# Prompt attention in two passes with keys on partitions, inside a hybrid decoder step on eight cores

## The chip, the cores and the metric

One Trainium2 chip, all 8 cores, one launch. Each core takes one role from its number. Core 0 computes the last 128 prompt tokens, core 2 the 384 before them, core 4 the first 512; cores 1, 5 and 6 compute the sample group; cores 3 and 7 stay idle. No core waits for another. The time is that of the slowest core, in microseconds (us). PE is the matmul engine (TensorE), DVE is VectorE, ACT is ScalarE, POOL is GpSimd, SP issues most DMAs.

## What is computed

A prompt of 1024 tokens passes one even layer (gated linear attention and multi-head latent attention, MLA, side by side) and one odd layer (a Griffin recurrence). The change touches MLA's prompt attention: 8 heads, queries and keys of 96 values, values of 64, causal, softmax over keys:

```
s = einsum('bqhd,bkhd->bhqk', qi, k)
s = where(kpos[None, :] <= qpos[:, None], s, -inf)
p = softmax(s, axis=-1)
o = einsum('bhqk,bkhd->bqhd', p, v)
```

The result is multiplied by a SiLU gate, joined with the linear attention's, and goes through the output projection. Everything is float32. A core must attend from all tokens up to its own last one, since the odd layer's recurrence needs them all: core 0 runs 1024 tokens through the even layer, core 2 runs 896, core 4 runs 512.

## The kernel before

`prompt_program` builds one role after the other: `norm_project_even`, `gla`, `mla_heads`, `prompt_attention`, `finish_even`, `recur_and_out`. Each is a block that ends for all engines before the next starts. Inside a block each engine runs the list of instructions in the order in which it is written; semaphores couple the engines. Nothing reorders them. Names in the profile carry `l_` for core 0.

Two kinds of matmul occur. An exact float32 matmul leaves two records in the trace. A rounded one (float32r) leaves one; where exactness is wanted from rounded operands, each operand is split into a rounded high half (an ACT copy, `split_high`, L191) and a low half (a subtraction, `split_low`, L196), and three matmuls are added up.

`mla_heads` makes, tile by tile of 128 tokens, queries and keys with features on partitions: `QT` and `KT` (96 x 8 heads x tokens) and values `VB` (tokens on partitions). For each tile DVE normalises and rotates, GpSimd makes the inverse roots (L92), PE turns the tiles, ACT copies them. At the end it already scores two units for attention.

`prompt_attention` goes by units: a tile `i` of 128 queries and one, two or four heads, so that a unit has at most 1024 score columns, in the order of `attention_units` (tiles 6, 7, then 5 down to 0). For each unit:
- PE: exact scores with queries on partitions (L924), in one of two PSUM pairs.
- DVE: adds the causal mask to the diagonal block (L933), takes the maxima (L934), negates them (L935).
- ACT: exponential with the maximum as bias and the sum accumulated (L1288).
- PE: turns the probabilities block by block with the identity (L1224); ACT (L1297) and DVE (L1334) copy them out of PSUM in turn.
- PE: values times turned probabilities, two heads side by side on the two halves of the array (L1241).
- DVE: reciprocals of the sums (L1327); GpSimd makes them diagonal matrices (L1269); PE multiplies these with ones (L1247), which spreads the reciprocals over partitions; DVE multiplies with the gate and the output (L1316, L1317).

PE runs, for unit n, the scores of n+1, then the turns of n, then the values of a group before. The gates `gbT` and the first output weights are loaded at the start; GpSimd splits one piece of weights on the way (L1275 and L196).

## Time and profile before

| | us |
|---|---|
| median of 3 runs | 883.49 (883.17 to 884.22) |
| the profiled execution | 886.29 |
| its span, core 0 | 884.4 |
| span of core 2, core 4 | 861.9, 598.7 |
| spans of the sample cores 1, 5, 6 | 616.2, 628.1, 639.6 |
| PE, DVE, ACT, POOL busy on core 0 | 796.3, 514.7, 408.0, 190.8 |

The span runs from the first to the last instruction of the slowest core. Busy times are those of one engine over the whole span and say nothing on which engine a stage waits for; the stages have to be read apart. Matmuls are pipelined, so the length of one record is longer than the spacing of two that follow each other: a price per matmul is read from the starts.

### The profile page before, as it was taken

The page shows a single profiled execution, that of the slowest core. Times are in us where ns is not written, and L with a number is a line of the kernel's source. Part 1 is how long each engine was busy: PE and PEld are TensorE (multiplying, and loading weights), DVE is VectorE, ACT ScalarE, POOL GpSimd, SP SyncE. Part 2 cuts the span into 40 slices and gives each one's busy share as a digit, 9 for nine tenths or more (in the row PEclk, how much of TensorE's full clock was granted, in tenths as well). Part 3 has the DMA queues.
Part 4 walks back from the last instruction along what each step waited for, and adds up shares of the span by engine and source line. Part 5 has one row for each costly group of instructions (what it writes and reads, how often), then busy time and mean ns, then how long its engine had stood idle before and what let it go on. Part 6 is the DMA issues. An engine that isn't in the chain of part 4 may idle for free. (4 is left out here: it accounts for less than half of the span.)

```text
span 884.4 us, 11507 instructions; the slowest of 8 cores (24.9 to 884.4 us)
## 1 busy us (share of the span) xinstructions
PE 796.3 (90%) x4444; PEld 630.9 (71%) x4444; DVE 514.7 (58%) x797; ACT 408.0 (46%) x635; POOL 190.8 (22%) x193
## 2 busy tenths in 40 slices
PE   4999999999996677997999998799998799898994
PEld 3878898667795556896666666578886588787751
DVE  5441302662202684997666666644325879999984
ACT  5540114772222442666544554434225167776772
POOL 2410000000002332343113222422000724345000
PEclk9999999999998676999999999989999999999997
DMA  8941314103116300000300000074222513112330
GB/s 275 297 83 35 90 45 134 48 26 99 62 62 237 110 7 21 19 13 11 133 1 1 2 1 1 3 237 143 76 73 84 139 49 95 48 48 84 132 119 28
DMA packets 57104, 70.08 MB, mean 79 GB/s; under 512 B 5058, under 2 KB 42322, under 8 KB 57042
## 3 DMA queue, kind: packets, MB, share of 16 engines
q1 hardware_dynamic: 52722, 62.25, 22.7%
q10 hardware_dynamic: 4320, 7.02, 2.1%
q8 instruction: 36, 0.59, 0.3%
q14 instruction: 26, 0.21, 0.1%
HBM read 56.26 MB, written 13.00 MB: 78 GB/s over the span
## 5 line engine op out<-in xcount | busy, mean ns | idle before, releaser
L496 PE MATMUL l_pz<-l_w_even_high,l_x_even_high 128*128 128x512 f32 (+2 forms) x256 | 95.1, 372 | 13.3 <-DVE l_w_even_low L196 11.8
L2740 PE MATMUL l_rg_u<-l_x_odd_high,l_rg_w_parts 128*128 128x512 f32 x320 | 101.2, 391 | 3.4 <-DVE l_x_odd_low L196 3.3
L496 PE MATMUL l_pz<-l_w_even_low,l_x_even_high 128*128 128x512 f32 (+2 forms) x256 | 92.9, 363 | 0.0
L496 PE MATMUL l_pz<-l_w_even_high,l_x_even_low 128*128 128x512 f32 (+2 forms) x256 | 92.7, 362 | 0.0
L924 PE MATMUL l_scores<-l_KT,l_QT 96*128 96x512 f32 (+3 forms) x192 | 74.3, 514 | 1.8 <-ACT l_KT L1070 1.8
L2740 PEld LDWEIGHTS l_rg_u<-l_x_odd_high,l_rg_w_parts 128*128 128x128 f32 x320 | 60.1, 188 | 17.2 <-DVE l_x_odd_low L196 4.5
L496 PEld LDWEIGHTS l_pz<-l_w_even_high,l_x_even_high 128*128 128x128 f32 x256 | 48.9, 191 | 23.0 <-DVE l_x_even_low L196 11.1
L1269 POOL TENSOR_SCALAR l_att_diag<-l_ident,l_att_rden 128x128 f32<-128x128 f32 x64 | 37.9, 605 | 118.5 <-DVE l_att_rden L1327 116.0
L2740 PE MATMUL l_rg_u<-l_x_odd_low,l_rg_w_parts 128*128 128x512 f32 x160 | 62.3, 390 | 0.0
L771 POOL TENSOR_TENSOR l_ga<-l_ga,l_out_norm 128x512 f32<-128x512 f32 x8 | 10.1, 1273 | 229.5 <-DMA l_cqk<-mid_l_cqk 229.5
L196 DVE TENSOR_TENSOR l_w_even_low<-l_w_even,l_w_even_high 128x512 fp32r<-128x512 f32 (+2 forms) x40 | 23.7, 620 | 57.8 <-ACT l_w_even_high L191 57.8
L1288 ACT ACTIVATE l_pr<-l_scores,l_score_maxima 128x896 f32<-128x896 f32 (+7 forms) x64 | 47.1, 739 | 20.8 <-DVE l_score_maxima L935 20.0
L496 PEld LDWEIGHTS l_pz<-l_w_even_high,l_x_even_low 128*128 128x128 f32 x256 | 48.9, 191 | 6.2
L496 PEld LDWEIGHTS l_pz<-l_w_even_low,l_x_even_high 128*128 128x128 f32 x256 | 49.1, 192 | 5.4
L924 PEld LDWEIGHTS l_scores<-l_KT,l_QT 96*128 96x128 f32 x192 | 32.3, 191 | 28.0 <-issue 26.6
L1297 ACT ACTIVATE l_prT<-l_att_pt 128x512 f32<-128x512 f32 x43 | 25.7, 598 | 53.8 <-PE l_att_pt L1224 53.8
L1224 PEld LDWEIGHTS l_att_pt<-l_ident,l_pr 128*128 128x128 f32 x288 | 33.9, 143 | 18.9 <-ACT l_pr L1288 11.4
L191 ACT ACTIVATE l_w_even_high<-l_w_even 128x512 fp32r<-128x512 f32 (+2 forms) x40 | 21.7, 571 | 53.6 <-PE l_pz L476 37.9
L934 DVE TENSOR_REDUCE l_score_maxima<-l_scores 128x1 f32<-128x896 f32 (+7 forms) x44 | 45.3, 1031 | 1.5
L1224 PE MATMUL l_att_pt<-l_ident,l_pr 128*128 128x128 f32 x288 | 40.0, 278 | 5.7 <-ACT l_pr L1288 5.7
L1241 PE MATMUL l_att_po<-l_prT,l_VB 128*64 128x128 f32 x576 | 41.1, 280 | 3.1 <-DVE l_big L1317 3.1
L476 PE MATMUL l_pz<-l_x_even_high,l_w_even_high 128*128 128x512 f32 x128 | 41.3, 404 | 2.5 <-DVE l_w_even_low L196 1.9
(269 smaller groups left out, 1812.0 us busy)
## 6 DMA issues: line engine op xcount, KB each, us to landing
l_w_even<-in_w_in_even SPq DMA_DIRECT2D x24, 256.0 KB, 3.7
l_out_w_raw<-in_w_in_odd SPq DMA_DIRECT2D x10, 512.0 KB, 5.2
l_out_w_raw<-in_w_out_even SPq DMA_DIRECT2D x8, 512.0 KB, 5.1
l_out_res<-in_x_p SPq DMA_DIRECT2D x8, 512.0 KB, 4.4
mid_l_x_mid<-l_out_y SPq DMA_DIRECT2D x8, 512.0 KB, 2.9
l_qm<-in_x_p SPq DMA_DIRECT2D x6, 512.0 KB, 8.7
l_cqk<-mid_l_cqk SPq DMA_DIRECT2D x8, 336.0 KB, 5.9
l_wu<-in_w_in_odd SPq DMA_DIRECT2D x5, 512.0 KB, 6.4
```

The costliest lines, as they stand in the source:

```text
L191: return act.activation(high, whole, ACT.Copy)
L196: return dve.tensor_tensor(low, whole, high.bitcast(F32), ALU.subtract)
L476: mm = pe.matmul(z[:, j, 0:n], w, x[:, k, t0:t0 + n], start=(k == 0 and part == 0), stop=(k == KC - 1 and part == 2))
L496: mm = pe.matmul(z[:, 0, 0:n], x[:, k, i * P:(i + 1) * P], w[:, m % PARTS, 0:n], start=(k == 0 and part == 0), stop=(k == KC - 1 and part ...
L924: mm = pe.matmul(scores_of(ps, i)[:, e, a:a + w], QT[:, h + e, i * P:(i + 1) * P], KT[:, h + e, a:a + w], start=True, stop=True)
L934: c.dve_steps(dve, dve.tensor_reduce(mx[:, at], scores, X, ALU.max))
L1224: mm = pe.transpose(pt[at % 2][:, b - lo, :], pr[:, n % 2, b * P:(b + 1) * P], c.ident[:, :])
L1241: mm = pe.matmul(out[w, p, :], VB[:, j, head * VD:(head + 1) * VD], prT[:, n % 4, b, :], start=(j == 0), stop=(j == i), skip_group_check=True)
L1269: last = pool.tensor_scalar(diag[:, g % 2, e, :], c.ident[:, :], rden[:, m:m + 1], None, ALU.mult)
L1288: ex = act.activation(pr[:, n % 2, e * L:(e + 1) * L], heads(n)[:, e, :], ACT.Exp, bias=mx[:, m:m + 1], accum_out=den[:, m:m + 1])
L1297: act.activation(prT[:, n % 4, lo:hi, :], pt[at % 2][:, 0:hi - lo, :], ACT.Copy).then_inc(kept_act, 1)
L2740: mm = pe.matmul(out, w[:, k, :], x[:, k, ts], start=(k == 0 and part == 0), stop=(k == KC - 1 and part == 2))
```

## The change

Attention goes by pairs of heads (4) and, within a pair, by chunks of 512 queries (two for core 0; 512 and 384 for core 2; one for core 4), in two passes.

- Pass one, `Pairs.score`: scores of the high halves alone, queries on partitions, one rounded matmul, the causal mask added by a further matmul of a rounded identity and the rounded mask. DVE takes the maxima (`biggest`). All units but the second of pair 0 go through one PSUM pair, `ps[0]`, each after the maxima of the one before; the first two are scored in `mla_heads`. `rows` turns a chunk's maxima into two rows in PSUM; ACT copies them, negated, into rows 96 and 97 of the high queries (`keep_rows`). The keys have ones and zeros in these two rows, so that the next matmul subtracts the maximum.
- Pass two, `score`: keys on partitions, 512 queries as columns, three rounded matmuls (four on the diagonal) into one of three PSUM banks. ACT's exponential (no bias, no sum) gives turned probabilities at once, so nothing is turned or copied. `value` multiplies them with the values, two heads side by side.
- Sums: DVE adds up the probability tiles of a chunk (`add`), PE spreads the sum with ones (`spread_sums`), DVE takes the reciprocal of 512 columns and multiplies with gate and output (`weigh`).
- High halves of pair 0, first chunk, are made by ACT in `mla_heads`, the others by ACT between the exponentials; low halves of pair 0 by DVE, of the later pairs by GpSimd.
- In `mla_heads` GpSimd starts with a memset and two copies for the extra rows. Gates come pair by pair. Buffers of the next stage are placed after attention; their loads stay where they were.

```diff
+AUG = QKD + 2
+PAIRS = HM // 2
...
+class Pairs:
...
+    def score(self, pe, k):
...
+        for i, e, out in self.blocks(k):
+            for a in range(0, (i + 1) * P, 512):
+                w = min(512, (i + 1) * P - a)
+                last = a + w == (i + 1) * P
+                mm = pe.matmul(out[:, a:a + w], q[0:QKD, e, i * P:(i + 1) * P], kk[0:QKD, e, a:a + w],
+                               start=True, stop=not last, skip_group_check=True)
+                if last:
+                    mm = pe.matmul(out[:, i * P:(i + 1) * P], self.ident_r[:, :], self.causal_r[:, :], start=False, stop=True,
+                                   skip_group_check=True)
...
+        for i in range(t0 // P, (t0 + n) // P):
+            mm = pe.matmul(self.ps[0][0:2, 0, i * P - t0:(i + 1) * P - t0], self.mx[:, g, i, :], self.ident_r[:, :],
+                           start=True, stop=True, skip_group_check=True)
...
+        return act.activation(self.high[g][0][QKD:AUG, :, t0:t0 + n], src, ACT.Copy, scale=-1.0)
...
             @block.gpsimd
             def _(pool):
+                pool.memset(pairs.QTl[QKD:AUG, :, :].bitcast(F32), 0.0).then_inc(extras, 1)
+                for e in range(2):
+                    one = c.ident[QKD:AUG, QKD + e:QKD + e + 1]
+                    row = over(one, 1, PAIRS).broadcast_to([2, PAIRS, c.seq])
+                    pool.wait_ge(extras, e + 1)
+                    pool.tensor_copy(KT[QKD:AUG, e::2, :], row).then_inc(extras, 1)
+                pool.wait_ge(extras, 3)
...
+                    if pairs.ahead and t == TILES - 2:
+                        act.wait_ge(causal_in, 16)
+                        act.activation(pairs.causal_r[:, :], causal[:, :], ACT.Copy)
+                        act.activation(pairs.ident_r[:, :], c.ident[:, :], ACT.Copy)
+                        act.wait_ge(extras, 3)
+                        act.wait_ge(KT_kept, t)
+                        pairs.make_high(act, 0, 0).then_inc(first_high, 1)
...
+                if pairs.ahead:
+                    dve.wait_ge(first_high, 1)
+                    pairs.make_low(dve, 0, 0)
+                for unit in range(pairs.ahead):
+                    dve.wait_ge(first_scored, unit + 1)
+                    pairs.biggest(dve, unit)
...
+                def screen(at):
+                    k = ordered[at]
+                    if at:
+                        if pairs.is_rows(ordered[at - 1]):
+                            pe.wait_ge(rows_kept, rows_until[at])
+                        else:
+                            pe.wait_ge(maxed, scores_until[at])
...
+                def score(n, e):
...
+                    pe.matmul(out, k[:, e, ks], q[:, e, qs], start=True, stop=False, skip_group_check=True)
+                    pe.matmul(out, k[:, e, ks], ql[:, qs], start=False, stop=False, skip_group_check=True)
+                    mm = pe.matmul(out, kl[:, ks], q[:, e, qs], start=False, stop=not diag, skip_group_check=True)
+                    if diag:
+                        mm = pe.matmul(out[:, 0:P], pairs.causal_r[:, :], pairs.ident_r[:, :], start=False, stop=True,
+                                       skip_group_check=True)
...
+                for n in range(N + 2):
+                    todo = list(range(at, at + len(maxima_at[n]))) if n < N else []
+                    at += len(todo)
                     if n < N:
-                        turn(n)
+                        score(n, 0)
+                        if len(todo) > 1:
+                            screen(todo.pop(0))
+                        score(n, 1)
+                    if todo:
+                        screen(todo.pop(0))
+                    if 1 <= n <= N:
+                        value(n - 1)
+                    for left in todo:
+                        screen(left)
+                    if n - 2 in ends:
+                        spread_sums(ends.index(n - 2))
...
+                for g, ch in low_order:
+                    pool.wait_ge(high_made, high_order.index((g, ch)) + 1)
+                    pairs.make_low(pool, g, ch).then_inc(low_by_pool, 1)
...
+                def weigh(m):
...
+                    dve.reciprocal(out, dn[:, 0:n]).then_inc(inverted, 1)
+                    dve.wait_ge(inverted, m + 1)
+                    dve.wait_ge(gates_in[g % 2], 16 * (g // 2 + 1))
+                    step(dve, dve.tensor_tensor(out, out, gates[:, g % 2, t0:t0 + n], ALU.mult))
+                    dve.tensor_tensor(big[:, 4 + g, t0:t0 + n], po[:, m % 2, 0:n], out, ALU.mult).then_inc(weighed, 1)
...
                 for n in range(N + 3):
                     if n < N:
+                        for k in maxima_at[n]:
+                            if not pairs.is_rows(k):
+                                biggest(at)
+                            at += 1
+                        if n == 1 and two:
+                            lows(0, 1)
+                    if 1 <= n <= N:
+                        add(n - 1)
+                    if n - 3 in ends:
+                        weigh(ends.index(n - 3))
```

PE in attention, before: the scores of one unit (tile 6, one head), the turns of the unit before it, the values and spread sums of a pair of heads. `l_scores` are score banks, `l_att_pt` takes the turned blocks, `l_att_po` the values:

```order
L924 MATMUL l_scores0<-l_KT,l_QT 128x512
L924 MATMUL l_scores0<-l_KT,l_QT 128x384
L1224 MATMUL l_att_pt0<-l_ident,l_pr 128x128 x4
L1224 MATMUL l_att_pt1<-l_ident,l_pr 128x128 x3
L1241 MATMUL l_att_po1<-l_prT,l_VB 64x128 x8
L1247 MATMUL l_att_po1<-l_att_diag,l_ones 64x128 x2
```

The same engine now, one step of pair 1, second chunk (512 queries, one tile of keys, both heads). L1355 to L1357 are pass two, L948 and L951 a unit of pass one for the next pair, L1372 the values of the step before:

```order
L1355 MATMUL l_scores1<-l_pair_high1 128x512
L1356 MATMUL l_scores1<-l_QT_low,l_pair_high1 128x512
L1357 MATMUL l_scores1<-l_pair_high1,l_KT_low 128x512
L948 MATMUL l_scores0<-l_pair_high0 128x512
L951 MATMUL l_scores0<-l_causal_rounded,l_ident_rounded 128x128
L948 MATMUL l_scores0<-l_pair_high0 128x512
L951 MATMUL l_scores0<-l_causal_rounded,l_ident_rounded 128x128
L1372 MATMUL l_att_po<-l_pT,l_VB 64x512 x2
```

The turns have gone, each score tile takes three matmuls, and the units of pass one stand between the scores and the values of a step.

DVE before, one unit of attention and one group's output (names as above; `l_den` holds sums, `l_att_gr` the gates times reciprocals):

```order
L933 TENSOR_TENSOR l_scores0<-l_scores0,l_causal 128x128
L934 TENSOR_REDUCE l_score_maxima<-l_scores0 128x1
L935 TENSOR_SCALAR l_score_maxima<-l_score_maxima 128x1
L1327 RECIPROCAL l_att_rden<-l_den 128x1
L1334 COPY l_prT<-l_att_pt1 128x384
L1316 TENSOR_TENSOR l_att_gr<-l_att_po0,l_gbT 128x128
L1317 TENSOR_TENSOR l_big<-l_att_po0,l_att_gr 128x128
```

DVE now, in a pair's second chunk, where the first chunk's output falls due (`l_att_total` holds the running sums, `l_att_dn` the spread ones, `l_pT` the probabilities):

```order
L970 TENSOR_REDUCE l_score_maxima<-l_scores0 128x2 x2
L1487 TENSOR_TENSOR l_att_total<-l_att_total,l_pT 128x2x128
L975 TENSOR_REDUCE l_score_maxima<-l_scores0 128x2 x2
L1483 TENSOR_TENSOR l_att_total<-l_pT 128x1024
L1495 RECIPROCAL l_att_gr<-l_att_dn 128x512
L1498 TENSOR_TENSOR l_att_gr<-l_att_gr,l_att_gates 128x512
L1499 TENSOR_TENSOR l_big<-l_att_po,l_att_gr 128x512
L1487 TENSOR_TENSOR l_att_total<-l_att_total,l_pT 128x1024
```

Every step now has an add of the probabilities beside its maxima, and a chunk's output is one block of three instructions of 512 columns, behind the add and ahead of the next unit's maxima.

GpSimd before, at the end of `gla` and the start of `mla_heads` (`l_rqk` holds the sums of squares of queries and keys):

```order
L92 TENSOR_TENSOR l_gla_r4<-l_gla_r4,l_mhalf 128x4
L687 UNCONDITIONAL_BRANCH
L127 ISA x2
L1049 UNCONDITIONAL_BRANCH
L92 TENSOR_TENSOR l_rqk<-l_rqk,l_mhalf 128x8 x16
```

GpSimd at the same place now (`l_QT_low` are the low halves of the queries):

```order
L92 TENSOR_TENSOR l_gla_r4<-l_gla_r4,l_mhalf 128x4
L687 UNCONDITIONAL_BRANCH
L127 ISA x2
L1120 UNCONDITIONAL_BRANCH
L1122 MEMSET l_QT_low 2x8192
L1127 COPY l_KT<-l_ident 2x4x1024 x2
L92 TENSOR_TENSOR l_rqk<-l_rqk,l_mhalf 128x8 x16
```

The memset and the two copies now stand ahead of the sixteen roots of the tiles.

## Rows read from the trace of the kernel before

**Rows 1.** Spans and granted clock of the two cores that end last.

```profile
core 0: 884.4 us, clock 0.954
...
core 2: 861.9 us, clock 0.947
```

**Rows 2.** Busy time by stretch, core 0: length, then busy us (instructions) of each engine.

```profile
core 0: us, PE busy (x) PEld busy (x) DVE busy (x) ACT busy (x) POOL busy (x), PEclk, DMA share, GB/s
336.60:417.40 80.80, 74.07 (x416) 65.05 (x416) 66.39 (x127) 45.96 (x66) 27.92 (x16) 0.94 0.04 15
417.40:573.70 156.30, 147.26 (x1176) 101.78 (x1176) 101.53 (x270) 76.54 (x171) 41.20 (x66) 0.99 0.06 21
573.70:884.40 310.70, 278.00 (x1244) 219.84 (x1244) 218.00 (x209) 163.71 (x191) 78.22 (x56) 0.96 0.31 96
```

**Rows 3.** Waits of attention, core 0: who waited for whom, us in total, times, longest.

```profile
ACT l_pr L1288 <- DVE l_score_maxima L935: 20.0, 38, 1.1
```

**Rows 4.** PE in order of time, one wide step of attention: start, us, instruction.

```profile
429.70 1.77 PE L924 MATMUL l_scores<-l_KT,l_QT 96*128 96x512 f32 x4
431.30 0.93 PE L1224 MATMUL l_att_pt<-l_ident,l_pr 128*128 128x128 f32 x7
432.16 0.88 PE L1241 MATMUL l_att_po<-l_prT,l_VB 128*64 128x128 f32 x12
432.97 0.70 PE L924 MATMUL l_scores<-l_KT,l_QT 96*128 96x512 f32 x1
```

**Rows 5.** PE in order of time, rounded operands of 512 columns, start and us.

```profile
640.24 0.63 PE L2823 MATMUL l_out_py<-l_out_w_low,l_out_x_high 128*128 128x512 f32 x2
640.71 0.61 PE L2823 MATMUL l_out_py<-l_out_w_high,l_out_x_low 128*128 128x512 f32 x2
```

**Rows 6.** The same of core 4, rounded operands of 256 columns.

```profile
352.58 0.28 PE L2740 MATMUL e_rg_u<-e_x_odd_high,e_rg_w_parts 128*128 128x256 f32 x1
352.70 0.28 PE L2740 MATMUL e_rg_u<-e_x_odd_low,e_rg_w_parts 128*128 128x256 f32 x1
```

**Rows 7.** Weight loads of exact 128-column scores, core 0, in order of time.

```profile
560.00 0.97 PEld L924 LDWEIGHTS l_scores<-l_KT,l_QT 96*128 96x128 f32 x8 [0.17 <-issue]
```

**Rows 8.** Groups by shape, 400 to 650 us: count, busy us, mean ns, idle before.

```profile
L934 DVE TENSOR_REDUCE l_score_maxima<-l_scores 128x1 f32<-128x1024 f32 x8 | 9.8, 1225 | 0.3
...
L196 DVE TENSOR_TENSOR l_out_w_low<-l_out_w_raw,l_out_w_high 128x1024 fp32r<-128x1024 f32 x7 | 8.5, 1224 | 5.4 <-ACT l_out_w_high L191 5.4
L191 ACT ACTIVATE l_out_x_high<-l_big 128x1024 fp32r<-128x1024 f32 x8 | 8.4, 1056 | 34.5 <-PE l_out_py L2823 29.2 <-PEq L1202 5.3
...
L1288 ACT ACTIVATE l_pr<-l_scores,l_score_maxima 128x512 f32<-128x512 f32 x8 | 5.4, 683 | 3.0 <-DVE l_score_maxima L935 3.0
...
L196 POOL TENSOR_TENSOR l_out_w_ahead_low<-l_out_w_raw,l_out_w_ahead_high 128x1024 fp32r<-128x1024 f32 x1 | 2.4, 2357 | 0.1
...
L934 DVE TENSOR_REDUCE l_score_maxima<-l_scores 128x4 f32<-128x512 f32 x2 | 1.4, 691 | 0.1
...
L1275 POOL CAST l_out_w_ahead_high<-l_out_w_raw 128x1024 fp32r<-128x1024 f32 x1 | 1.0, 1037 | 0.0
...
L1327 DVE RECIPROCAL l_att_rden<-l_den 128x4 f32<-128x4 f32 x4 | 0.7, 172 | 0.7 <-ACT l_pr L1288 0.7
```

**Rows 9.** The reciprocal of ten elements, by its line: min, median, max ns.

```profile
L2925 DVE RECIPROCAL l_rg_t<-l_rg_t x1: 217/217/217, 689.5 to 689.5; 128x10 f32<-128x10 f32 x1
```

**Rows 10.** Order of time behind attention: a DVE product beside a GpSimd subtraction.

```profile
758.02 3.22 POOL L196 TENSOR_TENSOR l_rg_w_parts<-l_wu,l_rg_w_parts 128x1024 fp32r<-128x1024 f32 x1
...
758.95 3.38 DVE L3277 TENSOR_TENSOR l_rg_b<-l_rg_b,l_rg_i 128x1024 f32<-128x1024 f32 x1
```

**Rows 11.** Order of time in the stretch ahead: GpSimd's first root and its reader.

```profile
350.00 1.64 POOL L92 TENSOR_TENSOR l_rqk<-l_rqk,l_mhalf 128x8 f32<-128x8 f32 x1 [16.93 <-DVE l_rqk L1123]
...
352.77 0.96 DVE L1129 TENSOR_TENSOR l_q<-l_q,l_rqk 128x768 f32<-128x768 f32 x1
```

**Rows 12.** Order of time at the end of attention, DVE.

```profile
572.99 0.42 DVE L1317 TENSOR_TENSOR l_big<-l_att_po,l_att_gr 128x256 f32<-128x256 f32 x1
```

## What was predicted, before the changed kernel ran

> **What bounds the kernel now.** I read the spans of the cores first. Core 0 (the last 128 prompt tokens, so the whole prompt of 1024) ends last, at 884.4 us; core 2 is next at 861.9 [rows 1]. Both run the changed code, core 2 with 896 tokens, so core 0 stays the one that counts unless it gains over 22 us alone. Then the stretches of core 0 [rows 2]: up-projection of queries and keys (336.6 to 417.4), attention (417.4 to 573.7, that is 156.3 us) and all behind it. The change touches the first two. In attention the matmul engine (PE) is busy 147.3 of 156.3 us at a granted clock of 0.99, VectorE (DVE) 101.5, ScalarE 76.5, GpSimd 41.2. The stretch is PE-bound: the longest chained wait of another engine, exponentials behind maxima, is 20.0 us in 38 waits [rows 3] and lies beside PE work. Only about 9 us is PE idle. In the stretch ahead DVE is the fullest where PE is waited for (66.4 of 80.8 us).
>
> So the question is PE time for the two ways of computing, and whether another engine fills up.
>
> **PE in attention, before.** One wide step holds scores of 512+384 columns, 7 transposes, 3 pairs of value matmuls [rows 4]. Scores start at 429.70, transposes at 431.30: 1.60 us for 896 columns, 1.79 ns a column. The 7 transposes take 0.86 us, 0.96 ns a column. The value matmuls (two heads side by side, each half the array) take 0.81 us for 384 columns, 2.1 ns a column with the hand-over. A head has 36 blocks of 128 = 4608 columns, eight heads 36,864. Scores 66, transposes 35, values (18,432 columns for pairs of heads) 39, sums (32 pairs of 128) 7: 147 us, as the busy row says.
>
> **PE, after.** Rounded operands run in one pass: 0.47 us for two of 512 columns, so 0.23 each, and 0.12 for 256 columns [rows 5, 6]; 384 I put between, at 0.175. For 128 columns no row of rounded operands exists. The nearest is the weight loads of 128-column scores: eight in 0.97 us, 0.11 apart [rows 7]; I take 0.115.
> Pass one (maxima from high halves): 48 matmuls of 512 columns (11.0), 16 of 384 (2.8), 16 of 256 (1.9), and 16 + 64 causal + 32 that turn the maxima into rows, of 128 columns (12.9): 28.6 us.
> Pass two (keys on partitions, three matmuls a tile): 144 of 512 (33.1), 48 of 384 (8.4), 48 of 256 (5.8), 48 + 64 causal of 128 (12.9): 60.2 us.
> Values: 18,432 columns at about 1.7 ns, 31, plus 48 hand-overs to half-array matmuls and back. Each is 0.81 less 384 x 1.7 = 0.16 us on one side and some 0.1 on the other: 0.3, so 14. Sums: 8 pairs of 512, 7.
> Total 141 us against 147. The transposes (35) go, but 66 us of exact scores come back as 89 us of two kinds. The gain on PE is only 6 us.
>
> **DVE, after.** Maxima: the same 36,864 elements; a reduce of 1024 takes 1.225 us, of 512 0.691 [rows 8]. Per pair of heads 11.5 us, four pairs 46, less 2 taken by the two units scored early: 44. The causal adds, the copies of turned probabilities and small steps go. New are the running sums: per pair of heads a copy and adds of 768, 512, 256, four of 1024, 768, 512, 256 elements, at the 1.224 us of 1024 [rows 8] 9.3 us, in all 37. New too is a reciprocal of 512 elements per pair and half of the prompt, 8 in all. The profile has 4 elements in 0.172 us [rows 8] and 10 in 0.217 [rows 9], 7.5 ns an element: 3.8 us each; with two products of 0.69 it makes 5.2 us, 8 times 42. Bounds for one: 0.7 us (as a product) to 4.0 (the slope on top of the 4-element row). The low halves of pair 0, second half: 2.4. DVE comes to 125 us of 156 instead of 101.
> The trace's slope is 7.5 ns an element. 
>
> **ScalarE.** 96 exponentials of at most 0.683 us, 7 pairs of rounding copies of 1.056 [rows 8] (15), 8 copies of maxima rows (8): under 90 us, and the accumulator reads go. It is hidden except where a copy of rows stands ahead of a chunk's first scores (about 0.7 us, seven times, in the coupling below).
>
> **GpSimd.** Six times two low halves, each a 1024-element subtraction as the 2.357 us one, plus one weight split of 1.037 + 2.357 [rows 8]: 32 us, none of it itself on the path. But DVE's adds read two SBUF tensors, and the rows after attention show what GpSimd's subtraction does to them: DVE's product of 1.22 us takes 3.38 beside it, and GpSimd's own 3.22 instead of 2.36 [rows 10]. Fourteen such GpSimd instructions, of which I let half cost DVE 1.2 us: 8 us of DVE, of which 3 reach PE.
>
> **How they couple.** The maxima units share one PSUM bank pair: PE scores a unit only when DVE has reduced the one before. Wide steps need 1.4 (scores) + 1.15 (values) + 0.5 (a unit) = 3.05 us of PE and 1.1 + 1.2 = 2.3 of DVE: PE leads. But three places are DVE's:
> 1. Start: last unit of pair 0, its reduce 1.2, maxima rows 0.4, ScalarE's copy 1.06, first scores 0.7, semaphores: 4 us before the first exponential.
> 2. Pair 0, first chunk: eight units of the second chunk plus its low halves inside four short steps. Each link is 0.5 PE + 1.02 DVE + about 0.3 of hand-over: 8 x 1.85 + 2.4 + 1.5 = 19 us, where PE has 12 us of work: +7.
> 3. Each later pair, short steps: PE 11.1, DVE 11.3 us with the reciprocal block in them, plus the waits for rows: 2 us each, three pairs, +6.
> Tail: after the last scores come exponentials 0.7, the last add 0.4, sums 0.9, reciprocal 3.8, two products 1.4, hand-overs: 8 us, of which PE's work is 1.5; +6.5. Before, DVE's last product starts at 572.99 [rows 12] and the same tail is inside the 9 idle us.
> Sum: 141 + 4 + 7 + 6 + 3 + 6.5 = 167.5; I round down to 165 since the last pair has no units to interleave and lets DVE catch up. Against 156.3 it is +9.
>
> **The stretch ahead of it.** GpSimd starts with a memset of 2 x 8192 and two copies of 4096 elements a partition. By the cast's 1.0 ns an element [rows 8] that is 16.6 us; at half that for the memset 12.4. Its first root was asked for at 350.00 after 16.93 idle us, of which some 13.4 lie in this block [rows 11]. DVE needs that root at 352.77, about 1.1 us of slack: a delay of 0 to 2.5 us, I take 1.5. ScalarE gets 2.8 us more near the end (two rounding copies of 128, two of 1024), of which 1 shows, and DVE's last work (two low halves, two units: 4.5 us) replaces 3.2: +1.3. Together +4, between 0.5 and 7.
>
> **The forecast.** The profiled execution took 886.3 us (span 884.4), 2.8 above the median. 886.3 + 9 + 4 = 899.3; against the median 883.5 that is 896.5, **897 us**. Its own range is 889 to 906. Behind attention the same work follows at the same pace.
>
> **Rivals.**
> A, PE stays the only bound, and DVE's work hides: start 3, first chunk 3, tail 5 on 141 = 152, -4; the stretch ahead +1: 880. For it: DVE has 31 us of room on average and the reciprocals stand behind the reduce of their step. Against it: the serial first chunk is in the code. Chance 0.17.
> B, narrow rounded matmuls don't run in one pass. Between 256 and 128 columns the trace has no row. If the 192 matmuls of 128 columns with wide weights took two more passes' worth, as the exact ones with 0.22 for both halves (two loads at 0.11), +0.107 each: +20 us, 917. For it: nothing seen but the gap in the rows. Chance 0.12.
> C, shared access of DVE and GpSimd decides. DVE's add is held until GpSimd's instruction ends, in all fourteen rather than half, at up to 2.4 us, and the reciprocal block falls behind it; from the point where DVE's total passes PE's 141 us each further us counts. 125 + 14 x 2 = 153 of DVE, with the start and tail 12 and half the coupling 6: 171 + hold-ups of the single bank, 175 to 178; with the stretch ahead 908 us. For it: rows 10. Chance 0.2.
> The Trainium skill ("SBUF — State Buffer", the section on who interferes with whom) says the same of a VectorE instruction with two SBUF inputs and a GpSimd one that reads SBUF: the second to issue is fully blocked. By that rule alone C holds wherever they meet; the one pair of rows agrees.
> D, gains and losses cancel: within 0.2%, 0.05. That the change does not do what it says: the maxima come from rounded operands, which shifts exponents and not times; no case of its own.
>
> **How the numbers follow.** Forecast 0.46, A 0.17, B 0.12, C 0.20, D 0.05. About 0.2% (1.8 us) is what a measurement here can tell from no change. Faster by more: 0.17, mostly A. Within: 0.05. Slower: 0.78. The range reaches into A (882) and past C into B (919).
>
> **What would show it.** In the profile after: PE's busy time in attention near 141 us with 25 us idle or more; reciprocals of 512 elements near 3.8 us; 128-column rounded matmuls about 0.115 apart; the first four steps after the start taking 19 us; adds of 1024 elements at 1.22, some stretched to 2.4 or more beside GpSimd's low halves; DVE near 130 us; GpSimd's first root later than before. It is wrong if attention is shorter than 156 us, if the reciprocals are under 1 us, or if anything behind attention moves.

## The result, and the profile after

The changed kernel takes 929.5 us (median of four runs, 927.0 to 937.4) against 883.9 of the kernel before on the same chip: a ratio of 1.053 (95% interval 1.046 to 1.059). That is slower, as forecast, but by 46 us, where 14 were forecast and the range ended at 919. The profiled execution took 927.0 us with a span of 924.5, 40.1 over that of the kernel before (884.4).

Core 0 still ends last. First its three stretches, cut where [rows 2] cut them (length, then busy us and instructions of each engine, PE's granted clock, DMA):

```profile
334.00:416.30 82.30, 74.02 (x420) 66.46 (x420) 68.66 (x126) 48.22 (x70) 41.35 (x19) 0.92 0.04 14
416.30:612.40 196.10, 162.71 (x756) 102.47 (x756) 128.28 (x115) 68.24 (x118) 34.28 (x14) 0.84 0.05 17
612.40:924.50 312.10, 281.84 (x1244) 223.65 (x1244) 217.34 (x209) 163.66 (x191) 76.49 (x56) 0.95 0.31 96
```

Up-projection takes 82.3 us (80.8 before) and ends 1.1 us earlier than before, at 416.3. All behind attention takes 312.1 (310.7). Attention takes 196.1 us where it took 156.3: 39.8 of the 40.1 us of the span's difference lie there. The granted clock in it is 0.84; [rows 2] had 0.99.

The same view by the pieces of attention: pair of heads 0 to 3, each with a short chunk of queries (4 steps of keys) and a long one (8 steps). The rows are the start, pair 0 short and long, pair 1 short and long, pair 2 long, pair 3 long with the tail.

```profile
416.30:420.40 4.10, 1.47 (x8) 0.90 (x8) 1.23 (x1) 3.01 (x3) 0.00 (x0) 0.74 0.66 210
420.40:447.10 26.70, 19.75 (x72) 13.93 (x73) 17.36 (x13) 6.39 (x11) 8.51 (x4) 0.63 0.12 47
447.10:482.90 35.80, 31.65 (x127) 20.02 (x127) 19.39 (x19) 11.17 (x19) 5.31 (x3) 0.73 0.00 0
482.90:494.60 11.70, 10.97 (x67) 7.27 (x65) 7.19 (x9) 6.26 (x11) 1.58 (x1) 1.00 0.00 1
494.60:527.20 32.60, 26.44 (x127) 16.65 (x127) 23.93 (x22) 11.18 (x19) 8.64 (x4) 0.90 0.05 17
...
538.90:574.60 35.70, 29.63 (x127) 18.14 (x127) 23.86 (x22) 11.18 (x19) 8.62 (x4) 0.81 0.05 15
...
586.30:612.40 26.10, 20.96 (x100) 10.99 (x100) 20.93 (x18) 8.28 (x16) 0.00 (x0) 0.94 0.00 1
```

The short chunks of pairs 1 to 3 are alike (one stands), 11.7 us at a clock of 1.00, PE 94% busy. What is long is the first chunk (26.7) and the three long chunks that hold units of pass one for the next pair, called screening here (35.8, 32.6, 35.7). In these the clock is 0.63, 0.73, 0.90 and 0.81, and DVE is never busy for more than three quarters of the time. PE is busy for 74% to 88% of it, at less than its full clock. So neither PE nor DVE is full there. The waits of attention say who stands for whom (us in total, times, longest):

```profile
DVE l_score_maxima L977 <- PE l_scores L951: 39.0, 28, 4.4
...
PE l_scores L948 <- DVE l_score_maxima L977: 14.1, 5, 4.2
...
PE l_scores L948 <- DVE l_score_maxima L970: 3.9, 2, 2.0
```

DVE waits 39 us for the scores of screening units, and PE waits 14.1 us in five turns for their reduce: each waits for the other across the one bank pair. Three of the five turns are of 4.1 us, one in each long chunk with screening; before them, in pairs 1 and 2, stands one of 2.0. One turn of 4.16, in order of time. DVE first:

```profile
508.33 3.35 DVE L1495 RECIPROCAL l_att_gr<-l_att_dn 128x512 f32<-128x512 f32 x1
511.72 1.80 DVE L1498 TENSOR_TENSOR l_att_gr<-l_att_gr,l_att_gates 128x512 f32<-128x512 f32 x1
513.56 0.69 DVE L1499 TENSOR_TENSOR l_big<-l_att_po,l_att_gr 128x512 f32<-128x512 f32 x1
514.17 1.22 DVE L1487 TENSOR_TENSOR l_att_total<-l_att_total,l_pT 128x1024 f32<-128x1024 f32 x1
515.30 0.82 DVE L977 TENSOR_REDUCE l_score_maxima<-l_scores 128x1 fp32r<-128x640 f32 x1
```

and PE, with the idle time before a row in brackets:

```profile
508.72 1.08 PE L1372 MATMUL l_att_po<-l_pT,l_VB 128*64 128x512 f32 x4
...
510.06 0.40 PE L1356 MATMUL l_scores<-l_QT_low,l_pair_high 98*128 98x512 f32 x1
...
510.93 0.28 PE L951 MATMUL l_scores<-l_causal_rounded,l_ident_rounded 128*128 128x128 f32 x1
...
516.17 0.90 PE L948 MATMUL l_scores<-l_pair_high 96*128 96x512 f32 x2 [4.16 <-DVE l_score_maxima L977]
...
517.22 1.98 PE L1372 MATMUL l_att_po<-l_pT,l_VB 128*64 128x512 f32 x4
...
519.61 0.52 PE L1356 MATMUL l_scores<-l_QT_low,l_pair_high 98*128 98x384 f32 x1
```

The unit whose reduce stands at 515.30 was scored by 511.2. DVE first does what was written ahead of it: the reciprocal of pair 1's short chunk, two products and an add, 7 us. The first product takes 1.80 us, 0.69 where GpSimd is idle. PE stands for 4.16 us. Then the value matmuls take 1.98 us that took 1.08 before the wait, and the starts of 384 columns are 0.32 apart where those of 512 were 0.23: the lower clock level, 1.2 instead of 2.4 GHz, until about 520.7.

In the first chunk DVE is stretched as well. GpSimd's and DVE's rows there:

```profile
438.51 2.36 POOL L196 TENSOR_TENSOR l_KT_low<-l_KT,l_pair_high 98x1024 fp32r<-98x1024 f32 x1 [29.04 <-ACT l_pair_high L191]
440.83 2.38 POOL L196 TENSOR_TENSOR l_QT_low<-l_QT,l_pair_high 96x1024 fp32r<-96x1024 f32 x1
443.17 1.76 POOL L1415 CAST l_out_w_ahead_high<-l_out_w_raw 128x1024 fp32r<-128x1024 f32 x1
445.00 2.35 POOL L196 TENSOR_TENSOR l_out_w_ahead_low<-l_out_w_raw,l_out_w_ahead_high 128x1024 fp32r<-128x1024 f32 x1
```

```profile
438.89 2.13 DVE L1482 COPY l_att_total<-l_pT 128x256 f32<-128x256 f32 x1
440.94 3.09 DVE L1483 TENSOR_TENSOR l_att_total<-l_pT 128x768 f32<-128x768 f32 x1
443.95 1.21 DVE L977 TENSOR_REDUCE l_score_maxima<-l_scores 128x1 fp32r<-128x1024 f32 x1
445.09 2.81 DVE L1487 TENSOR_TENSOR l_att_total<-l_att_total,l_pT 128x512 f32<-128x512 f32 x1
```

The copy of 256 elements takes 2.13 us (0.28 in a later chunk), the adds of 768 and 512 take 3.09 and 2.81 (0.95 and 0.68). Each ends about its own time after the end of the GpSimd subtraction beside it: for the copy, 440.87 + 0.28 is 441.15, and it ends at 441.02. The reduce at 443.95, which reads PSUM alone, keeps its 1.21 us beside GpSimd's cast. The Trainium skill ("SBUF — State Buffer", the section on who interferes with whom) says that a VectorE instruction with two SBUF inputs contends with a GpSimd one that reads SBUF, that one in a mode with both ports, as a copy can be, contends too, and that the later to issue is blocked until the first has ended. The trace agrees for all three.

### The profile page after: what moved, and what is told of

It is laid out like the page before. It is cut to its first block and busy times, and to the rows that moved or that the text cites. A ratio compares the mean times of both kernels' runs of the same rounds, so it can differ in the third digit from the quotient of the medians.

```text
span 924.5 us, 10327 instructions; the slowest of 8 cores (23.6 to 924.5 us)
## 1 busy us (share of the span) xinstructions
PE 814.4 (88%) x4028; PEld 636.4 (69%) x4028; DVE 542.1 (59%) x642; ACT 401.8 (43%) x586; POOL 196.2 (21%) x144
## 5 line engine op out<-in xcount | busy, mean ns | idle before, releaser
L2935 PEld LDWEIGHTS l_rg_u<-l_x_odd_high,l_rg_w_parts 128*128 128x128 f32 x320 | 60.7, 190 | 16.8 <-DVE l_x_odd_low L196 4.0
L1435 ACT ACTIVATE l_pT<-l_scores 128x512 f32<-128x512 f32 (+3 forms) x64 | 31.3, 490 | 90.2 <-PE l_scores L1359 59.6
L977 DVE TENSOR_REDUCE l_score_maxima<-l_scores 128x1 fp32r<-128x640 f32 (+3 forms) x32 | 32.8, 1024 | 39.0 <-PE l_scores L951 39.0
L1372 PE MATMUL l_att_po<-l_pT,l_VB 128*64 128x512 f32 (+3 forms) x192 | 47.4, 578 | 0.2 <-DVE l_big L1499 0.2
L196 POOL TENSOR_TENSOR l_KT_low<-l_KT,l_pair_high 98x1024 fp32r<-98x1024 f32 x6 | 16.2, 2708 | 116.2 <-ACT l_pair_high L191 116.2
L476 PE MATMUL l_pz<-l_x_even_high,l_w_even_low 128*128 128x512 f32 x128 | 40.4, 397 | 0.0
L476 PE MATMUL l_pz<-l_x_even_low,l_w_even_high 128*128 128x512 f32 x128 | 40.3, 396 | 0.0
L3449 DVE SCALAR_TENSOR_TENSOR l_rg_xc<-l_up,l_rg_vecs,l_rg_xc 128x1024 f32<-128x1024 f32 x30 | 39.1, 1303 | 1.1
L612 ACT ACTIVATE l_even_out<-l_pz,l_norm_ri 128x400 f32<-128x400 f32 (+2 forms) x24 | 14.2, 594 | 56.0 <-PE l_pz L496 55.9
L948 PE MATMUL l_scores<-l_pair_high 96*128 96x512 f32 (+3 forms) x72 | 24.1, 408 | 16.3 <-DVE l_score_maxima L977 12.4
```

The costliest lines, as they stand in the source:

```text
L196: return dve.tensor_tensor(low, whole, high.bitcast(F32), ALU.subtract)
L476: mm = pe.matmul(z[:, j, 0:n], w, x[:, k, t0:t0 + n], start=(k == 0 and part == 0), stop=(k == KC - 1 and part == 2))
L612: act.activation(dst, z[:, 0, 0:w], ACT.Silu if b == GA else ACT.Copy, scale=ri[:, i:i + 1])\
L948: mm = pe.matmul(out[:, a:a + w], q[0:QKD, e, i * P:(i + 1) * P], kk[0:QKD, e, a:a + w], start=True, stop=not last, skip_group_check=True)
L977: return dve.tensor_reduce(self.mx[:, g, what[0], what[1]:what[1] + 1], at, X, ALU.max)
L1372: mm = pe.matmul(po[half, m % 2, off:off + w], VB[:, j, head * VD:(head + 1) * VD], pT[:, n % 4, e, 0:w], start=(j == 0), stop=(n in ends) ...
```

## The experiments

Three theories, and later a fourth. **W**: PE waits for a DVE block, and comes back at the lower clock level. **D**: DVE is held by GpSimd. **K**: the clock falls with the kind of matmuls, whatever they wait for. **S**: in the first chunk the single bank pair makes a chain. Times are compared with the 929.5 (927.0 in its profiled execution) of the changed kernel, and lengths are core 0's, from one profiled execution each. The runs lie on several chips, on which the kernel before took 883.7 to 885.1 us, so a difference of 2 us between two of them tells nothing. The windows are always the same pieces.

**Copies for the reciprocals.** The division is left out: the output is multiplied by the sums.

```
-  dve.reciprocal(out, dn[:, 0:n]).then_inc(inverted, 1)
+  dve.tensor_copy(out, dn[:, 0:n]).then_inc(inverted, 1)
```

> Left out: the division. The eight reciprocals of 512 elements become copies of the same 512, so the attention output is multiplied by the sums instead. Theory W (VectorE's block of reciprocal, product and product stands in order ahead of a maxima reduce for which TensorE waits, and TensorE comes back from each such wait at the lower of its two clock levels): the reciprocal of 3.35 us becomes some 0.6, the three waits of 4.1 us of the matmul engine fall to about 1.4, the granted clock behind them stays up, the tail is 2.7 us shorter; in all -14 us (range -9 to -20) from the 927 of the changed kernel, near 913. Theory D (VectorE held by GpSimd's subtractions decides): the product of 1.80 us beside GpSimd stays, adds stay stretched, only the tail and a little more comes back, -3 to -6. Theory K (the clock falls with the kind of matmuls, whatever they wait for): -8 from the waits alone, the granted clock of each stretch stays as it was (0.64, 0.74, 0.90, 0.81).

Measured 920.0 us. Attention is 190.6, 5.5 shorter. In the windows of this kernel:

```profile
493.50:526.80 33.30, 28.94 (x127) 18.27 (x127) 22.13 (x21) 11.19 (x19) 9.46 (x4) 0.85 0.06 16
...
583.30:606.20 22.90, 20.65 (x100) 11.02 (x100) 13.07 (x17) 8.29 (x16) 0.00 (x0) 1.00 0.00 1
```

Only the tail is shorter as expected (26.1 to 22.9), and one long chunk by 2.6; the other is 0.7 longer at a clock of 0.85 instead of 0.90. W's number of 14 was missed, and by this run alone K fits as well (8 us, clocks about as they were). The three waits fell from 4.1 to 3.3 us and not to 1.4, and the clock did not come back. DVE's rows say why they fell so little:

```profile
506.25 0.68 DVE L1495 COPY l_att_gr<-l_att_dn 128x512 f32<-128x512 f32 x1
506.96 2.16 DVE L1498 TENSOR_TENSOR l_att_gr<-l_att_gr,l_att_gates 128x512 f32<-128x512 f32 x1
...
509.77 2.66 DVE L1487 TENSOR_TENSOR l_att_total<-l_att_total,l_pT 128x1024 f32<-128x1024 f32 x1
```

The block starts its product earlier beside GpSimd's two subtractions (505.82 to 511.34), and product and add take 2.16 and 2.66 us for 1.80 and 1.22. Of the 2.7 us that the copy saves, 1.8 go there: W and D act on the same wait.

**Matmuls without use where PE waits.** `fill(n)` issues n rounded matmuls of 512 columns into the bank of the sums; `late_fill` marks the three units behind the reciprocals.

```
+FILLS, LATE = 3, 12
...
+                    if two and at <= len(before) + 8:
+                        fill(12 if at == len(before) + 8 else FILLS)
+                    if two and at in late_fill:
+                        pe.wait_ge(inverted, late_fill[at])
+                        fill(LATE, units[k][0])
...
+                    if two and n == 0 and e == 0:
+                        fill(4)
```

> Added: matmuls without use, 512 columns of rounded operands into the bank of the sums, where TensorE would wait: 4 and 3 at the start, 3 ahead of each of pair 0's second-chunk units, 12 ahead of its maxima rows, 12 in each of the three 4.1 us waits behind the reciprocals; 78 in all, 18 us of matmul time at 0.23 each. Nothing is taken out. Theory W (the lower clock comes from the waits): the granted clock of the first chunk of pair 0 rises from 0.64 to 0.85 or more, that of the second from 0.74, and behind the filled waits the matmuls keep 0.23 per 512 columns; what the clock costs (some 22 us over the stretch) comes back to a large part, what the fillers delay is some 8: total -5 to -14. Theory K (the clock goes with the kind of matmuls): the clocks stay within 0.05 of what they were, and the time grows by 8 to 18 us. Theory D says nothing on the clock: VectorE decides, so +-3.

Measured 923.3, 6.2 less. The rows of the first two chunks:

```profile
421.80:445.40 23.60, 20.99 (x109) 15.41 (x109) 16.85 (x13) 6.40 (x11) 8.44 (x4) 1.00 0.10 42
445.40:480.00 34.60, 33.22 (x140) 21.31 (x140) 19.70 (x19) 11.18 (x19) 5.52 (x3) 0.80 0.00 0
```

The first chunk now has its clock at 1.00 (0.63 before), with the same work plus 37 fillers. This tells against K. But the chunk takes 23.6 us for 26.7: at the full clock it is still far from the 12 us that its own matmuls need (e7_all, below). So the lower level was real there, yet it explains 3.1 us and not the length. In the long chunks the fillers gave no clear gain: pair 0's is 1.2 shorter (34.6), pair 1's 3.9 longer (36.5, clock 0.81) and pair 2's 3.6 shorter (32.1, clock 0.95).

**No low halves by GpSimd.** Those of pairs 1 to 3 are left out; pass two reads pair 0's in their place.

```
-  ql, kl = pairs.QTl[:, head, :], pairs.KTl[:, head, :]
+  ql, kl = pairs.QTl[:, e, :], pairs.KTl[:, e, :]
-  pairs.make_low(pool, g, ch).then_inc(low_by_pool, 1)
+  pool.sem_inc(low_by_pool, 1)
```

> Left out: the low halves of pairs 1 to 3 (twelve subtractions of GpSimd, 30 us); pass two reads pair 0's in their place, with the same number of matmuls. GpSimd's split of one weight block stays. Theory D (shared access of VectorE and GpSimd decides): the stretched VectorE operations beside them (2.13, 3.09, 2.81 and the products of 1.80) go back to 0.28, 0.95, 0.68 and 0.7: 6 us in pair 0's first chunk and 1.1 in each of six blocks, 12 to 16 us in all. Theory W: the products inside the three blocks get 1.1 shorter each, 3.3 us with the clock 5; part of pair 0's stretched operations stays because the weight split moves there: -4 to -8. Theory K: -3 to -6, clocks unchanged.

Measured 921.8. The first chunk takes 23.1 for 26.7. Of the long ones pair 0's is 1.1 longer (36.9, clock 0.69), pair 1's the same, pair 2's 3.1 shorter (32.6, clock 0.84 for 0.81). Attention is 5.7 shorter in all. D's 12 to 16 was missed, W's 4 to 8 holds. So D is a part, and most of it in one place. GpSimd's split of a weight block stays here and still holds two instructions of the first chunk.

**Reciprocals in four pieces.** In each step the maxima reduce and the add come first, then two pieces of 128 columns; the products a step later.

```
+                    ins = dve.reciprocal(gr[:, m % 2, lo:hi], dn[:, lo:hi])
...
                     if n - 3 in ends:
-                        weigh(ends.index(n - 3))
+                        m = ends.index(n - 3)
+                        for piece in range(PIECES if n == N + 2 else 2):
+                            invert(m, piece)
...
+                    if n - 4 in ends:
+                        invert(ends.index(n - 4), 2)
+                        invert(ends.index(n - 4), 3)
+                    if n - 5 in ends:
+                        weigh(ends.index(n - 5))
```

> Same work in another order: each reciprocal of 512 is made as four of 128 columns, two a step, with a step's maxima reduce and add between, and the products one step later; only the last stays in one piece. Theory W (it is the block in front of the awaited reduce that costs, not VectorE's sum of work): the three waits of 4.1 us become some 1 to 2, the clock behind them stays up: -8 to -14 us against the changed kernel. Rival, VectorE's total of work bounds the stretch: no change, or +1 to +2 for 21 more instructions. Theory D: products that no longer stand beside GpSimd's subtractions save up to 1.1 each, -3 to -6.

Measured 918.1, 11.4 less and within W's 8 to 14.

```profile
494.70:523.70 29.00, 25.88 (x127) 16.30 (x127) 22.46 (x27) 11.18 (x19) 10.02 (x4) 0.94 0.05 19
```

```profile
513.17 0.61 PE L949 MATMUL l_scores<-l_pair_high 96*128 96x512 f32 x2 [2.14 <-DVE l_score_maxima L978]
```

Two long chunks fall from 32.6 and 35.7 to 29.0, with nearly the same sum of DVE work (22.5 for 23.9 us). The wait is 2.14 instead of 4.16. The next run has 29.0 for both again. So it is the block in front of the awaited reduce that counts, not DVE's total. Pair 0's long chunk stays (36.2 at a clock of 0.69), though its wait fell to 2.12 too; the level is already low as it begins (its first score matmul takes 0.76 us, 0.47 in the later pairs).

**Also GpSimd later.** Its first low halves and weight split wait for the adds of the first chunk.

```
+  if two and (g, ch) == (1, 0):
+      pool.wait_ge(added, added_until[start[0, 1]])
```

> The split reciprocals of e4_split, and GpSimd's first low halves (pair 1, first chunk) and its weight split behind them start only when VectorE has made the adds of pair 0's first chunk. Nothing is left out. Theory D (shared access): the adds of 2.13, 3.09 and 2.81 us there go back to 0.28, 0.95 and 0.68, and the first chunk shrinks from 26.7 by 5 to 6 us; total near 912. Theory S (the first chunk is a chain screen, reduce, screen, reduce through one bank pair, so the adds count only where they stand in it): 3 to 4 us, as with the low halves left out (26.7 to 23.1). Theory W adds nothing here: the clock of that chunk stays at 0.63 since the waits stay.

Measured 907.6 (904.6 to 913.0; the trace is that of 913.0). The first chunk takes 22.6 at a clock of 0.65, pair 0's long chunk 33.8 instead of 36.2. The copy and the adds of the first chunk are back at 0.28, 0.95 and 0.68. Taking away the contention whole is worth 4.1 us there, nearer to S's 3 to 4 than to D's 5 to 6.

**Two bank pairs in the first chunk.** Alone, on the changed kernel: pair 0's eight units of the second chunk alternate between the old bank pair and two banks that stand unused until then.

```
+  po_dn = c.ps(ctx, "att_po", [P, 3, 512])
+  po, dn, pairs.alt = po_dn[:, 0:2, :], po_dn[:, 2, :], po_dn[:, 1:3, :]
...
-  pe.wait_ge(maxed, scores_until[at])
+  doubled = two and units[k][0] == 0 and not pairs.is_rows(k)
+  pe.wait_ge(maxed, scores_until[at - doubled])
```

> The changed kernel with one thing different: pair 0's eight second-chunk screening units alternate between two bank pairs (the second is made of banks that stand unused until then), so TensorE can score a unit while VectorE reduces the one before. Theory S (single-bank chain sets the first chunk): 26.7 us fall to 19 to 22, VectorE's own work there being 17.4, and the granted clock rises since TensorE waits less; total -5 to -8 against 927 with what the clock gives behind it. Theory D (VectorE's stretched operations decide): 0 to -2, since the 17.4 us and their order stay. Theory that the lower clock alone decides: 0 to -3, as filling showed (26.7 to 23.6 with the clock at 1.00).

Measured 922.9.

```profile
419.80:439.20 19.40, 17.62 (x72) 12.85 (x72) 12.88 (x13) 6.28 (x11) 3.73 (x2) 0.68 0.15 58
...
534.30:571.90 37.60, 31.46 (x128) 19.11 (x128) 23.97 (x22) 11.18 (x19) 8.63 (x4) 0.77 0.04 14
```

The first chunk falls by 7.3 us to 19.4, at a clock of 0.68, where S said 19 to 22. But not all of this is S's. The expectation took DVE's own 17.4 us there as fixed, and they fell to 12.9:

```profile
435.20 0.28 DVE L1487 COPY l_att_total<-l_pT 128x256 f32<-128x256 f32 x1
435.39 0.95 DVE L1488 TENSOR_TENSOR l_att_total<-l_pT 128x768 f32<-128x768 f32 x1
```

DVE came to its copy and first add just before GpSimd's first subtraction (435.47) and was not held. Up to the seventh reduce the chunk took 14.3 us, 17.4 in the changed kernel: 3.1 from the second bank pair. From there to its end it took 5.1 us for 9.4, and e5_split_later, with one bank pair and GpSimd later, took 5.2. So 3.1 us are the chain's own as far as these rows show, and 4.2 are the contention that e5_split_later also took away. Two later chunks, which the edit does not touch, got 3.1 (35.7) and 1.9 us longer at lower clocks (0.81 and 0.77 for 0.90 and 0.81). Where the low level falls differs between executions or with what ran before; one trace each does not say which. So a change of 2 or 3 us in one long chunk of one trace is not evidence by itself.

**All of it.** Split reciprocals, two bank pairs, GpSimd later, the low halves of pair 0's second chunk by GpSimd, 14 fillers at the start.

```
+                if two:
+                    fill(6)
                 for at in range(len(before)):
                     screen(at)
+                if two:
+                    fill(8)
...
-                for g, ch in low_order:
+                for g, ch in [(0, 1)] * two + low_order:
...
-                        if n == 1 and two:
-                            lows(0, 1)
```

> Everything together, nothing left out: split reciprocals, alternating bank pairs in the first chunk, the low halves of pair 0's second chunk by GpSimd at once and those of pair 1 after the adds, and 14 matmuls without use while TensorE waits at the start. If waits and clock are the whole surplus over the plain sum of work (165 forecast, 196 measured): first chunk 16 to 19 us at a clock over 0.9, second chunk from 35.8 to 27 to 29, the others 29.0 as with split reciprocals: attention 166 to 174, total 895 to 904. If something else holds the stretch (VectorE's sum of 128 us, in-order coupling not named yet): attention over 178, total over 906. In no case under the 883.5 of before.

Measured 900.0. Then the same with the value matmuls between two units of one step (the diff is that of the next experiment):

> e7_all, and in a step with two screening units the value matmuls of the step before stand between them, not behind both. In e4_split TensorE waited 2.14 us for the reduce of the first of two units of 640 columns while value matmuls of 1 us stood ready behind. Theory W: the wait falls to 1.1 or less in each of three long chunks, and the lower clock behind it (3.4 us each) may go: -3 to -8 against e7_all. Rival (VectorE's sum decides): the wait moves to the next unit, 0 to -1.

Measured 898.2 (ratio to the kernel before 1.014, 1.007 to 1.020), 1.8 less, where 3 to 8 were expected. One row of e7_all, then two of e8_all_value:

```profile
422.80:436.60 13.80, 11.96 (x73) 8.83 (x72) 9.49 (x11) 6.28 (x11) 1.08 (x1) 1.00 0.08 31
```

```profile
437.50:468.70 31.20, 29.67 (x128) 18.95 (x128) 17.85 (x21) 11.17 (x19) 14.07 (x6) 0.81 0.00 1
...
480.40:507.30 26.90, 24.39 (x128) 15.54 (x128) 22.26 (x27) 11.18 (x19) 9.95 (x4) 1.00 0.07 20
```

The first chunk, 26.7 in the changed kernel, takes 13.8 at a clock of 1.00. The effects on it, each counted once as an estimate from these runs, are 3.1 (clock), 4.1 (GpSimd), 3.1 (second bank pair) and 2.4 for DVE's two low halves that GpSimd now makes: 12.7, and 12.9 came. In e8_all_value the long chunks of pairs 1 and 2 take 26.9 at 1.00 (29.0 and 30.6 in e7_all), with waits of 1.1 us instead of 2.1, but the first chunk and pair 0's long one got 1.1 and 1.6 longer at lower clocks. Attention is 170.7 and 167.6 us. That 167.6 is the forecast's sum of 167.5 is in part luck: the first chunk takes 14.9 where 19 were put, and the long chunks with the last take 111.7 where 105.5 were.

**The value matmuls alone**, on the changed kernel:

```
+  several = len(todo) > 1
...
-  if todo:
+  if todo and not several:
       screen(todo.pop(0))
   if 1 <= n <= N:
       value(n - 1)
```

> The changed kernel with one thing different: in a step with two screening units the value matmuls of the step before stand ahead of the second unit instead of behind it. The wait of 4.1 us for VectorE's block is the longest of its kind, and 1.08 us of value matmuls move into it: theory W says each of three waits is 1.1 to 2 us shorter, with the clock behind it -3 to -7 in all against 927. Rival (VectorE's sum of 128 us decides): 0 to -1, since VectorE does the same in the same order.

Measured 929.7: nothing, where 3 to 7 us were expected. PE's rows at the same place as above:

```profile
511.70 1.08 PE L1372 MATMUL l_att_po<-l_pT,l_VB 128*64 128x512 f32 x4
515.94 0.56 PE L948 MATMUL l_scores<-l_pair_high 96*128 96x512 f32 x2 [3.16 <-DVE l_score_maxima L977]
...
516.71 0.52 PE L1356 MATMUL l_scores<-l_QT_low,l_pair_high 98*128 98x384 f32 x1
```

The value matmuls (1.08) moved into the wait, which is 3.16 instead of 4.16. But the low level, which in the changed kernel stood at the first matmul behind the wait, now starts after it (512 columns at 515.94 still take 0.56 for two, where 0.90 stood; 384 at 516.71 take 0.32 each) and so lies wholly on work. The chunk takes 32.5 us for 32.6, and the three long ones with screening are 1.3 us shorter together. In this trace more than that is lost elsewhere: the first chunk takes 27.6 at a clock of 0.50, and from the end of pair 2's long chunk a whole stretch stayed low:

```profile
561.00:573.60 12.60, 12.60 (x44) 8.33 (x43) 6.58 (x7) 2.30 (x6) 0.00 (x0) 0.50 0.01 1
573.60:585.00 11.40, 11.40 (x36) 7.49 (x34) 3.43 (x5) 2.17 (x4) 0.00 (x0) 0.51 0.00 0
```

PE is busy without a gap here and its clock is 0.50 for 24 us. Why it did not rise is open; pair 3's short chunk, in which it ends, took 16.8 us instead of 11.7. Whether the other two executions (929.0 and 931.6) had this stretch, no trace shows.

**Fillers in the waits of e8_all_value**, 11 of them ahead of pair 0's second chunk, measured twice; the rows are of the second:

```
+                    at_rows = two and units[k][0:3] == (0, "rows", 1)
+                    if at_rows:
+                        pe.wait_ge(exped, 6)
+                        fill(6, third)
...
+                        if at_rows:
+                            fill(5, third)
```

> e8_all_value, and 11 more matmuls without use (512 columns, into the third score bank) while TensorE waits for the last maxima of pair 0's second chunk and for ScalarE's copy of the rows: 6 ahead of the rows, 5 behind. The waits themselves stay. There the clock fell in e8_all_value (0.81 in the second chunk, 31.2 us against 26.9 of the same chunk of pairs 1 and 2 at 1.00). Theory W (the level is lost in these waits and only the level makes the difference): the second chunk runs at 0.97 or more and takes 27 to 28 us, attention 163 to 165, total -3 to -4, near 894. Rival (something else is special in pair 0's second chunk, as GpSimd's low halves and weight split there, 14 us of it): the clock rises but the chunk stays over 30, total +-1. Rival K: neither clock nor time moves, +1 for the fillers.

> The kernel of e9_wait_fill once more, for a trace of it (11 matmuls without use in the waits ahead of pair 0's second chunk). Its times were 896 to 898, about 1 under e8_all_value, so either the second chunk's clock did not rise or it rose and the time went elsewhere. Theory W: the second chunk at 0.97 or more takes 27 to 28 us (31.2 at 0.81 in e8_all_value). Rival (GpSimd's 14 us of low halves and weight split lie there and hold it): the clock rises and it still takes 30 or more. Rival (a wait further on sets the clock again): clock under 0.9 in this chunk.

Measured 897.2 and 896.2.

```profile
437.60:467.40 29.80, 26.91 (x127) 17.50 (x127) 19.64 (x21) 11.17 (x19) 14.68 (x6) 0.89 0.00 1
```

The chunk starts at the full level now, but has a clock of 0.89 and takes 29.8 (31.2 before, 27 to 28 expected): a wait of 2.88 us lies in it, where e8_all_value had 1.11. An add of 1024 takes 2.96 beside GpSimd's subtraction for the weight split and another 1.73 beside one for the low halves, which were put there to free the first chunk. W missed again, and the rival of a clock under 0.9 by a wait further on holds. The chunk is 1.4 us shorter, and 2.9 are left over pairs 1 and 2; that GpSimd makes them is argued from these rows, no run took it away. The whole times of e8_all_value and of these two, 1.014, 1.013 and 1.015 of the kernel before, can't be told apart.

**The same with copies for the reciprocals**, so with the division left out.

> The same with copies in place of the divisions (left out: the division, so the output is multiplied by the sums). VectorE's work falls from 115 to some 93 us. If TensorE alone bounds attention once waits and clock are gone, only the tail gets shorter: the last four reciprocals of 128 columns (0.88 each by e4_split) become four copies of some 0.2: -2.7 us, and the other chunks keep their length within 0.5 us. If VectorE's sum still counts, the long chunks fall from 26.9 by 1 us or more each: -6 or more in all.

Measured 887.1: 9 us less, and 1.005 of the kernel before (1.001 to 1.008).

```profile
475.80:501.10 25.30, 24.11 (x127) 15.62 (x127) 20.25 (x26) 11.18 (x19) 10.04 (x4) 1.00 0.07 21
...
549.90:573.00 23.10, 20.65 (x100) 11.01 (x100) 13.35 (x24) 8.28 (x16) 0.00 (x0) 1.00 0.00 0
```

The tail gives 3.6, the long chunks 1.5 to 2.6 each: the second case, DVE still counts there. In e1_copy the same edit had moved the long chunks by -2.6 to +0.7. The division costs this design some 9 us, and without it and with everything mended it would draw nearly level. No version that computes the outputs beat the kernel before; the lowest time is that of e12_wait_fill_again at 1.015 (1.011 to 1.018).

## Why the prediction was wrong

The direction held, and the start, the first chunk and the tail cost time for the reasons given. But the place that it called free of DVE, the long chunks, cost most, so the size missed for a wrong mechanism there. Its own steps in order:

- **"Core 0 stays the one that counts"**, and the change touches two stretches: held.
- **PE's work of 141 us**: held as work, failed as time. Rounded matmuls of 128 columns are 0.06 to 0.11 us apart at the full level (0.115 assumed; B falls), 512 take 0.23, 384 take 0.17 to 0.18. Cleared of waits, pairs 1 and 2 have PE busy for 10.9 and 24.4 us at a clock of 1.00; four times their sum is 141. In the changed kernel PE is busy for 162.7.
- **DVE's work of 125 us**: 128.3, in part by luck, since two misses offset each other. The eight reciprocals were 3.6 us less in all, and instructions held by GpSimd, for which 8 us stood outside the 125, took 6.1 us more in the first chunk alone. The reciprocal of 512 elements takes 3.35 us, 6.5 ns an element, under the 3.8 of my slope; the pieces of 128 take some 0.9 each. The estimate of 4.3 us from the Trainium skill's repeat count ("VectorE: DVE Perf Modes", walkthrough of the 8-slice pipeline) was too long by 1 us.
- **Start 4 us, short chunks 13, tail 8 us**: the start took 4.1 to the first scores and 5.9 to the first exponential, for which the 4 stood; the short chunks took 11.7, the tail some 6.5 from the last exponential. Together they hold none of the miss.
- **First chunk 19 us**: 26.7. The chain of eight links was seen and priced at 1.85 each with 0.3 of hand-over; the first links took 2.0 to 2.3, with screening scores at the lower level (two matmuls and the mask 1.06 instead of 0.62), and three DVE instructions of 1.9 us together took 8.0 beside GpSimd. The forecast gave this 3 us for the whole of attention. This chunk is 7.7 us of the miss of 28.6 (196.1 for 167.5), and the short chunks give 3.9 back.
- **"Wide steps need 3.05 us of PE and 2.3 of DVE: PE leads"**: this is the step that failed, and 24.7 of the 28.6 us lie in it. 167.5 (rounded down to 165 for the last pair, 26.1 long) less 4, 19 and three times 13 leaves 105.5 us for the three long chunks and the last; they took 130.2, 24.7 more. About half of that is standing and half slower work: PE is idle for 21.5 us in them, where the forecast had some 9.5, and busy for 108.7, where it had some 96. Averages of a step hide the order inside it. The reciprocal block of 5.8 us was put in the short steps, with 2 us for each later pair. It also stands in the long chunk, ahead of the first of two screening units through one bank pair, and PE waits 4.1 us in each of the three long chunks, and 2.0 more in those of pairs 1 and 2. Splitting the block took 3.6 and 6.7 us off these two. That a DVE instruction in this block was itself held by GpSimd (1.80 for 0.69) is part of the 4.1.
- **The clock**: the sum was made from rows at 0.99 [rows 2], and no term asked what the waits it forecast would do to it. The forecast had 25 us of PE idle; the trace has 33.4. What was mis-sized was the work beside it: PE busy 162.7 for 141, since 63% to 90% of the full clock was granted in the first chunk and the three long ones in which it waited. What this costs in time is less than those 22 us, as the filled first chunk shows (clock 0.63 to 1.00, 3.1 us gained). For a long chunk the nearest pair is 29.0 at 0.94 with a wait of 2.14 (e4_split) against 26.9 at 1.00 with one of 1.12 (e8_all_value).
- **The stretch ahead, +4**: it grew by 1.5 us and ended 1.1 earlier. GpSimd's memset and copies took 6.92 and 7.27 us, within the bounds. The first root came 0.18 us behind them, 1.2 us later in the stretch than before, but its reader on DVE came only 0.2 later: the slack took it, where 1.5 us of delay were put.

```profile
334.09 6.92 POOL L1122 MEMSET l_QT_low<- 2x8192 f32 x1 [3.75 <-POOLq L687]
341.08 7.27 POOL L1127 COPY l_KT<-l_ident 2x4096 f32<-2x4096 f32 x2
348.53 3.23 POOL L92 TENSOR_TENSOR l_rqk<-l_rqk,l_mhalf 128x8 f32<-128x8 f32 x2 [0.18 <-DVE l_rqk L1212]
```

- **Behind attention nothing moves**: held, 312.1 for 310.7.

Of the rivals, A (PE the only bound) and B fell. C (GpSimd holds DVE in all fourteen meetings, 908) named a real mechanism: it is worth 6 us of attention where the low halves are left out (e3_nolow), 4 of them in the first chunk, and it kept the waits of e1_copy long. No rival said that PE would wait for DVE and run at 1.2 GHz after it.

## What to carry to other kernels

Where two engines pass one buffer back and forth, sum the chain, not the engines: list what each has in order ahead of the instruction that the other waits for, and split or move the longest of it. Then price PE's work behind each such wait at the lower clock as well: in e4_split the wait of 2.14 us was followed by some 3.5 us at half the clock, an estimated 1.7 us more. The Trainium skill ("TensorE: Matmul & The Clock Gate", section "HAM oscillation — how this bites in real kernels") describes a matmul kernel that waits for its next transfer after each short burst and starts every burst at the low clock; here PE did so behind each of the three 4.1 us waits for DVE. Part of what an edit gains in a wait can be lost again to the level or to another engine's contention, so such edits are judged together: alone they gave 0 to 11 us, together 33. And when an edit moves two things in time, as the second bank pair did with the add and GpSimd's subtraction, read both before giving the gain to one cause.

## What was not expected of the hardware

- The granted clock stayed at 0.50 over 24 us in which no idle row of PE stands (the two rows at 561 and 573.6 above). Why is open.
- A wait that got 1.0 us shorter took 0.1 us off its chunk (e11_value_only, pair 1), as the low level began later and covered more work.
- A copy of 256 elements takes 2.13 us beside a GpSimd subtraction and 0.28 without. The reciprocal at 508.33, which reads PSUM, takes 3.35 us beside GpSimd's subtractions and 3.36 at 607.57 without them.
